# First two weight units multiplied feature block by feature block, with the shift columns on TensorE

### What is the reference?

```python
cond = jax.nn.silu(c)
for i in range(DEPTH):
    mod = (cond @ ada_w[i] + ada_b[i])[:, None, :]
    sh1, sc1, g1, sh2, sc2, g2 = jnp.split(mod, 6, axis=-1)
    h = rms_norm(x) * (1.0 + sc1) + sh1
    proj = h @ w_in[i]
    z, xs, bm, cm, dt_raw, u, v = jnp.split(proj, splits, axis=-1)
    ...
```

### What does the change do?

Loads: after the first modulation block comes x, after the second come the first two weight units, into two buffers of their own (`first_raw`, placed where z and v will be), then modulation blocks 2 to 7. Their high and low parts have their own places too. The sh1 half of each modulation block is laid out with inputs on the partitions, and TensorE multiplies it with a column form of silu(c) (`ccol`), eight matmuls of one column for each block; VectorE reduces only the sc1 half and adds the biases column by column. ScalarE writes `hT` for a pair of blocks as soon as its two blocks are modulated, and TensorE multiplies each pair of blocks for both units, between the shift products of later blocks. The dt products come after both units. The core of the diff:

```diff
-START = KD
+START = KD - AHEAD
...
+        first_raw = [place(f"first_raw{n}", [P, UNIT], at=a)[0] for n, a in enumerate((at_z, at_v))]
+        first_high, _ = place("first_high", [P, UNIT], F32R, at=at_u)
+        first_low, _ = place("first_low", [P, UNIT], F32R, at=at_z)
...
+            if n == 0:
+                return first_high[:], first_low[:]
...
 
             sp.dma_start(condb[:], c_in[0].partition_broadcast(P)).then_inc(c_landed, 16)
             sp.dma_start(params_sb[:], params).then_inc(small_landed, 16)
-            for k in range(START):
+            for k in range(KD):
 
                 load(k - START, ada_first[k])
-                if k == 1:
+                if k == 0:
                     for t in range(NT):
                         sp.dma_start(x[:, t], x_in[0, t * P:(t + 1) * P, :]).then_inc(x_landed, 16)
+                if k == 1:
+                    sp.dma_start(first_raw[0][:], win_units[0, 0]).then_inc(first_landed0, 16)
+                    sp.dma_start(first_raw[1][:], win_units[0, 1]).then_inc(first_landed1, 16)
 
             for layer in range(LAYERS):
-                for i in range(AHEAD):
+                for i in range(AHEAD) if layer else range(AHEAD, 2 * AHEAD):
                     load(first_win[layer] + i, win_units[layer, i])
                 if layer:
                     sp.wait_ge(x_done, 2)
...
 
             act.wait_ge(c_landed, 16)
             act.activation(condb[:], condb[:], ACT.Silu).then_inc(cond_ready, 1)
+            act.wait_ge(small_landed, 16)
+            act.activation(ccol, ccol, ACT.Silu).then_inc(cond_ready, 1)
             act.wait_ge(consts, 1)
-            act.wait_ge(small_landed, 16)
             act.wait_ge(x_landed, 16 * NT)
             norm = 0
             for layer in range(LAYERS):
...
                 if layer == 0:
                     root_mean(norm)
                     hi(g0)
-                    hi(g0 + 1)
+                    for b in range(4):
+                        act.wait_ge(xT_ps, b + 1)
+                        act.wait_ge(split_done, 2 * b + 2)
+                        for k in (2 * b, 2 * b + 1):
+                            ins = act.activation(hT[:, k], B[4 + b][:, k % 2 * SEQ:k % 2 * SEQ + SEQ], ACT.Identity, bias=mod[:, SH1, k:k + 1], scale=mod[:, SC1, k:k + 1])
+                        ins.then_inc(hT_done, 1)
+                        act.wait_ge(hT_done, b + 1)
+                        act.activation(hTh[:, 2 * b:2 * b + 2], hT[:, 2 * b:2 * b + 2], ACT.Copy).then_inc(hTh_done, 1)
+                        if b == 0:
+                            hi(g0 + 1)
+                    hi(g0 + 2)
                 else:
                     hi(g0)
                     hi(g0 + 1)
                     root_mean(norm)
-                turned_hi(2 * layer)
+                    turned_hi(2 * layer)
                 norm += 1
                 def gated_high(b):
...
             def unit(n, turn):
                 pe.wait_ge(split_done, START + n + 1 + RING * turn)
 
+            def first_units():
+
+                def shift(k):
+                    pe.wait_ge(landed[k % RING], 16 * (k // RING + 1))
+                    if k >= 2:
+                        pe.wait_ge(split_done, k - 1)
+                    for kk in range(KD):
+                        ins = pe.matmul(B[2 + k % 2][:, k:k + 1], raw[:, k % RING, kk * P:kk * P + P], ccol[:, kk:kk + 1], start=(kk == 0), stop=(kk == KD - 1), skip_group_check=True)
+                    ins.then_inc(sh_ps, 1)
+
+                def products(k):
+                    for n in range(AHEAD):
+                        if k == 0:
+                            pe.wait_ge(first_split, n + 1)
+                        h, l = whl(n, KD)
+                        for c in range(2):
+                            ins = three(B[n][:, c * SEQ:c * SEQ + SEQ], 1, k == KD - 1, h[:, k, c * P:c * P + P], l[:, k, c * P:c * P + P], hTh[:, k], hTl[:, k])
+                        if k == KD - 1:
+                            ins.then_inc(gemm_done, 1)
+
+                pe.wait_ge(cond_ready, 2)
+                shift(0)
+                shift(1)
+                turn_x(0)
+                for n in range(AHEAD):
+                    pe.matmul(B[n][:], zeros[0:1, 0:P], zeros[0:1, :], start=True, stop=False, skip_group_check=True)
+                shift(2)
+                shift(3)
+                for b in range(4):
+                    pe.wait_ge(hTl_done, b + 1)
+                    products(2 * b)
+                    products(2 * b + 1)
+                    if b < 2:
+                        shift(2 * b + 4)
+                        shift(2 * b + 5)
+
             def whl(n, k):
                 return (w.rearrange("p (k n) -> p k n", k=k) for w in pair_of(n))
...
                 ins.then_inc(gb_ps, 1)
 
             pe.wait_ge(consts, 1)
-            turn_x(0)
+            first_units()
 
             for layer in range(LAYERS):
                 if layer:
...
                 for i in range(WIN):
                     if i >= 2:
                         pe.wait_ge(proj_evac, WIN * layer + i - 1)
-                    if i < 8 or 12 <= i < 16:
+                    if layer == 0 and i < AHEAD:
+                        pass
+                    elif i < 8 or 12 <= i < 16:
                         turned(g0 + i, B[i % 2], h_ready(8 * layer) if i == 0 else None)
                     else:
                         natural(g0 + i, 0, lambda t: B[i % 2][:, t * PANEL:(t + 1) * PANEL], hTh, hTl, NT)
...
 
             dve.wait_ge(consts, 1)
             dve.wait_ge(cond_ready, 1)
-            for k in range(START):
+            dve.wait_ge(small_landed, 16)
+            scale_bias = abcol[:, SC1 * KD:SC1 * KD + KD]
+            link(dve.tensor_scalar(scale_bias, scale_bias, 1.0, None, ALU.add))
+
+            def first_low_part(b):
+                dve.wait_ge(hTh_done, b + 1)
+                dve.tensor_tensor(hTl[:, 2 * b:2 * b + 2], hT[:, 2 * b:2 * b + 2], hTh[:, 2 * b:2 * b + 2].bitcast(F32), ALU.subtract).then_inc(hTl_done, 1)
+
+            for k in range(KD):
                 dve.wait_ge(landed[k % RING], 16 * (k // RING + 1))
-                for seg in (SH1, SC1):
-                    ins = dve.tensor_tensor_reduce(raw[:, k % RING, seg * D:seg * D + D], raw[:, k % RING, seg * D:seg * D + D], condb[:], 1.0, 0.0, ALU.mult, ALU.add, mod[:, seg, k:k + 1])
-                ins.then_inc(split_done, 1)
-                if k == 5:
+                half = raw[:, k % RING, D:2 * D]
+                link(dve.tensor_tensor_reduce(half, half, condb[:], 1.0, 0.0, ALU.mult, ALU.add, mod[:, SC1, k:k + 1]))
+                ins = dve.tensor_tensor(mod[:, SC1, k:k + 1], mod[:, SC1, k:k + 1], scale_bias[:, k:k + 1], ALU.add)
+                if k == KD - 1:
+                    ins.then_inc(mod_done, 2)
+                dve.wait_ge(sh_ps, k + 1)
+                dve.tensor_tensor(mod[:, SH1, k:k + 1], B[2 + k % 2][:, k:k + 1], abcol[:, SH1 * KD + k:SH1 * KD + k + 1], ALU.add).then_inc(split_done, 1)
+                if k == 1:
                     normalise(0, 0)
                     normalise(0, 1)
-            lo(first_win[0])
-            dve.wait_ge(small_landed, 16)
-            dve.wait_ge(split_done, START)
-            dve.tensor_tensor(mod[:, 0:2].rearrange("p a k -> p (a k)"), mod[:, 0:2].rearrange("p a k -> p (a k)"), abcol[:, 0:2 * KD], ALU.add).then_inc(mod_done, 2)
+                    lo(0)
+                if k == 2:
+                    lo(1)
+                if k > 2 and k % 2:
+                    first_low_part(k // 2 - 1)
+            first_low_part(3)
+            lo(2)
 
             norm = 0
             for layer in range(LAYERS):
...
```

More of the change, by code:

```diff
@@ L202, in hybrid_trunk @@
         slots, _ = place("slots", [P, P])
-        params_sb, _ = place("params_sb", [P, LAYERS * (SMALL + SEG * KD)])
+        params_sb, _ = place("params_sb", [P, LAYERS * (SMALL + SEG * KD) + KD])
+        ccol = params_sb[:, LAYERS * (SMALL + SEG * KD):]
         pcol = params_sb[:, 0:LAYERS * SMALL].rearrange("p (l n) -> p l n", l=LAYERS)
-        abcol = params_sb[:, LAYERS * SMALL:]
+        abcol = params_sb[:, LAYERS * SMALL:LAYERS * (SMALL + SEG * KD)]
         mod, _ = place("mod", [P, LAYERS * SEG, KD])
@@ L228, in hybrid_trunk @@
         ada_landed = [sem(f"ada_landed{s}") for s in range(2)]
-        (hi_done, split_done, gemm_done, ada_used, mod_done, consts, c_landed, small_landed,
+        (first_landed0, first_landed1, first_split, sh_ps, hi_done, split_done, gemm_done, ada_used, mod_done, consts, c_landed, small_landed,
          cond_ready, x_landed, rms_done, xn_ready, xT_ps, hT_done, hTh_done, hTl_done, ws_landed, wsT_ps,
@@ L239, in hybrid_trunk @@
          fn_landed, out_done, stored) = [sem(n) for n in (
-            "hi_done split_done gemm_done ada_used mod_done consts c_landed small_landed "
+            "first_landed0 first_landed1 first_split sh_ps hi_done split_done gemm_done ada_used mod_done consts c_landed small_landed "
```

(24 more changed lines are left out.)

### What does the profiler show before the change?

How to read it: one execution, slowest core, us unless ns; L and a number is a source line. 1 busy time by engine, 2 the same in 40 slices (tenths; PEclk the granted TensorE clock), 3 DMA queues, 4 the chain that set the end, 5 groups by cost and what they waited for, 6 DMA issues and landing times.

```text
span 1461.0 us, 20902 instructions
## 1 busy us (share of the span) xinstructions
PE 1358.4 (93%) x7844; PEld 1169.3 (80%) x7848; DVE 1226.0 (84%) x1371; ACT 931.4 (64%) x930; POOL 52.6 (4%) x51
## 2 busy tenths in 40 slices
PE   0998998999998998998899999999999999999994
PEld 0988986899996988976788878788787887878773
DVE  6698779877775788786788998989989899898996
ACT  2557554433434566553567887778877788777884
POOL 0003100000000004101000000000000000000000
PEclk9899999999999999999899999999999999999998
DMA  9667536577883729443399999999999999999991
GB/s 370 230 240 264 213 130 244 193 297 294 310 322 121 306 89 348 143 135 112 144 356 366 372 409 384 365 365 384 409 382 370 366 376 409 382 365 357 399 421 71
DMA packets 71703, 431.52 MB, mean 295 GB/s; under 512 B 9600, under 2 KB 12096, under 8 KB 25408
## 3 DMA queue, kind: packets, MB, share of 16 engines
q1 hardware_dynamic: 69216, 426.12, 75.5%
q10 hardware_dynamic: 2400, 4.23, 0.9%
HBM read 429.24 MB, written 1.08 MB: 295 GB/s over the span
## 4 chain that ended last, share of the span: by engine, by line
PE 60%; DVE 25%; issue 5%; ACT 5%; DMA 4%; SPq 0%; DVEq 0%; ACTq 0%
PE bank L792 16%; PE bank L794 15%; PE bank L793 15%; DVE wl L1653 11%; DVE wl L1218 3%; ACT wh L717 2%; PE bank L1079 2%; PE bank L1109 2%; DMA adaw<-in_ada_w 2%; PE bank L1110 2%; DVE adaw L1227 2%; PE bank L1124 1%; PE bank L894 1%; DVE xbc L1417 1%; ACT wh L504 1%
## 5 line engine op out<-in xcount | busy, mean ns | idle before, releaser
L1653 DVE TENSOR_TENSOR wl<-raw,wh 128x2048 fp32r<-128x2048 f32 x261 | 593.2, 2290 | 51.7 <-ACT wh L717 51.1
L717 ACT ACTIVATE wh<-raw 128x2048 fp32r<-128x2048 f32 x261 | 494.9, 1912 | 59.6 <-PE bank L794 59.5
L1218 DVE TENSOR_TENSOR wl<-raw,wh 128x2048 fp32r<-128x2048 f32 x92 | 212.7, 2312 | 79.4 <-ACT wh L504 79.1
L504 ACT ACTIVATE wh<-raw 128x2048 fp32r<-128x2048 f32 x92 | 175.9, 1915 | 127.5 <-PE bank L794 85.1
L792 PE MATMUL bank<-wh,hTh 128*128 128x256 f32 x608 | 174.0, 286 | 1.7 <-DVE hTl L1246 1.7
L793 PE MATMUL bank<-wl,hTh 128*128 128x256 f32 x608 | 171.6, 282 | 0.0
L794 PE MATMUL bank<-wh,hTl 128*128 128x256 f32 x608 | 171.6, 282 | 0.0
L1109 PE MATMUL bank<-wh,jobs 128*128 128x512 f32 x352 | 143.9, 409 | 4.3 <-DVE wl L1653 3.3
L792 PE MATMUL bank<-wh,jobh 128*128 128x512 f32 x352 | 142.9, 406 | 2.6 <-DVE wl L1653 2.4
L794 PE MATMUL bank<-wh,jobl 128*128 128x512 f32 x352 | 138.8, 394 | 0.0
L793 PE MATMUL bank<-wl,jobh 128*128 128x512 f32 x352 | 138.7, 394 | 0.0
(11 more groups left out here) (314 smaller groups left out, 2424.6 us busy)
## 6 DMA issues: line engine op xcount, KB each, us to landing
raw<-in_moe_units SPq DMA_DIRECT2D x264, 1024.0 KB, 7.2
raw<-in_win_units SPq DMA_DIRECT2D x40, 1024.0 KB, 9.2
adaw<-in_ada_w SPq DMA_DIRECT2D x80, 512.0 KB, 5.0
raw<-in_dense_units SPq DMA_DIRECT2D x33, 1024.0 KB, 9.0
raw<-in_wout_units SPq DMA_DIRECT2D x16, 1024.0 KB, 4.9
raw<-in_ada_first SPq DMA_DIRECT2D x8, 1024.0 KB, 14.6
dec<-acs_rows_dram ACTq DMA_DIRECT2D x16, 256.0 KB, 7.0
x<-in_x SPq DMA_DIRECT2D x2, 512.0 KB, 10.3
```

Source lines behind the costliest of these rows:

```text
L504: act.activation(pair_of(n)[0], raw[:, slot(n)], ACT.Copy).then_inc(hi_done, 1)
L717: act.activation(pair_of(n)[0], raw[:, slot(n)], ACT.Copy).then_inc(hi_done, 1)
L1218: dve.tensor_tensor(l, raw[:, slot(n)], h.bitcast(F32), ALU.subtract).then_inc(split_done, 1)
L1653: dve.tensor_tensor(l, raw[:, slot(n)], h.bitcast(F32), ALU.subtract).then_inc(split_done, 1)
```

### How long did it take before?

| | before |
|---|---|
| device time, median of 3 (lowest, highest) | 1471.28 us (1463.03, 1472.09) |
| profiled execution, its time | 1463.05 us |
| its span | 1461.0 us |
| TensorE busy | 1358.4 us (93%) |
| VectorE busy | 1226.0 us (84%) |
| ScalarE busy | 931.4 us (64%) |
| HBM read | 429.24 MB, 295 GB/s over the span |

### Did it help?

The kernel needs nearly the same time, 0.37% more.

The changed kernel took 1475.83 us, the median of nine runs (1471.27 to 1478.70), and the kernel before 1471.19 us in the nine runs beside it (1463.03 to 1474.19). The ratio is 1.0037 with a 95% interval of 1.0021 to 1.0054: slower by about 5 us, 3 to 8 by the interval. The forecast was 2 us faster.

The account below looks back on a forecast made before the run. TensorE was taken to bound the kernel (93% busy). From 29, blocks 16, shifts 7 and hand-offs 2 gave 54, with dt products 57.6 against 57.96; 0 to -4 us, taken as -2: 1469 us, range 1461 to 1479.

Parts of the forecast that it names:

- The mechanism named: Opening: loads would let both units end near 43 us, saving about 11, but TensorE, now doing shift columns, would not keep up.
- The loads' side: Opening: last modulation block lands near 34 us, both units end near 43, saving about 11 us if TensorE kept up.
- the alternation: TensorE in the opening: light shifts alternate with dense products, 0.11 us a dense matmul at clock 0.98, 0.24 at 0.50.
- First products near 29: Opening: the sum of blocks, shifts and hand-offs starts from the first low part, near 29 us.
- A shift: One shift column of 16 instructions on TensorE: about 1.8 us, from the dt products' 32 instructions in 3.64 us.
- Four blocks of 24 products: Products of the first two units on TensorE: four blocks at about 4 us, 16 us in the sum.
- Four shifts 7, two waits for a low part 2: Opening, besides the products: four shifts take 7 us and two hand-offs 2, giving 54 us before the dt products.
- The low clock behind the dt products: After the dt products: a low clock recurs, clock 0.71 in the earlier stretch; named without a size of its own.
- The sign: Whole kernel: a gain, 0 to -4 us taken as -2; chance of faster by over 1% 0.06, within 1% 0.88.
- The 62 instructions in 7.0 us: Row of the kernel before, read as dense matmuls at 0.11 us each at clock 0.98.
- the 21 in 5.0 us: Row of the kernel before, read as dense matmuls at 0.24 us each at clock 0.50.
- The forecast's slower case: Opening: shifts hold the clock at 0.5, units end near 68, time 1484 us; chance of slower by over 1% 0.06.

### Why was the prediction wrong?

**Main cause.** Moving the shift columns to TensorE cost more than the early loads and the order by feature blocks brought. The kernel took 1475.83 us, 1.0037 of the kernel before, and in the opening TensorE came to the dt products, which stand behind the first two units, at 59.91 us. With the shift columns alone put back on VectorE it came to them at 46.27, 13.6 us sooner, and the kernel took 1464.08 us, 0.9974 of the kernel before. Without any shift products it came to them at 41.34. In the changed kernel TensorE is the limit there: VectorE stood idle 6.2 us at a time for a shift column, with all its own inputs there.

**The mechanism named was the right one, the direction was not.** The forecast was that the loads would allow the two units to end near 43 us, that TensorE would not keep up, and that light shifts and dense products would alternate at a mixed clock, so that nearly nothing was left of 11 us. The loads' side held (41.34 without shifts), and so did the alternation. The forecast then set 0 to 4 us of gain; measured was a loss of about 5 (3 to 8 by the interval). That 1475.83 us lies within the range of 1461 to 1479 says only that the range was wide.

**The terms that were mis-sized.** They go by the start of the dt products, forecast 54 us, measured 59.9.
- First products near 29: they started at 31.13. A shift (16 instructions) was priced at 1.8 us from the dt products, 32 instructions in 3.64 us, but those had run at the fast pace, behind 48 dense matmuls. The first four shifts run with nothing dense before them and took 3.5 us each (0.22 an instruction); VectorE waited 3.83 us for the third of them before it could go on.
- Four blocks of 24 products at about 4 us, 16 in all: 19.1. The sum took them as half slow. The first three were slow from end to end (5.3 us each). In the first two the pace rose only at about the end of the block, and then it was the next shifts that had it; the fourth, with no shifts between it and the third, took 3.3. With all shifts put ahead of the products the same four blocks took 13.7 us.
- Four shifts 7, two waits for a low part 2: 7.9 and 1.7, nearly right.
- The low clock behind the dt products, named and left out of the sum. The forecast compared the end of the dt products, 57.6, with 57.96, the end of unit 1 in the kernel before. There the low clock fell on unit 1, within the 57.96; now it falls on unit 2 (the third; they are numbered from 0), which took 7.3 us (63.40 to 70.72) instead of 5.8 (57.76 to 63.52). That is 1.6 us which the comparison doesn't see.

Together that is 5.6 us at the start of unit 2 (63.40 against 57.76) and 7.2 us at its end. The whole time moved by 3 to 8 us. The other versions agree: with the shifts on VectorE, unit 2 ended 6.4 us before that of the kernel before, and the interval of the whole time was -7.2 to -0.4; with all shifts ahead of the products it ended 2.8 us later, and the interval was -2.2 to +4.7.

**The step that failed** is the pricing of both kinds of work by rows that ran at the fast pace, or half at it, where in this order the slow pace comes with the order itself: 3.5 us for an early shift instead of 1.8, and 19.1 us for the four blocks instead of 16. The sign had little under it in any case. The forecast's own sum came to 57.6 against 57.96, a gain of 0.4 us, and the low clock put at nothing is worth 1.6 us by the same trace of the kernel before, where the unit behind the dt products took 7.3 us (50.45 to 57.76) and the next 5.8. With that term the sum is a loss of about 1 us, and nothing in it gives a gain of 2.

Two of its readings were loose. The 62 instructions in 7.0 us, from which it had 0.11 us a dense matmul, are half dt products; the dense ones alone, 29 in 3.3 us, give the same figure by luck. And the 21 in 5.0 us hold hand-offs between the pairs of feature blocks; start to start the slow products are 0.21 us apart, not 0.24. The forecast's slower case, with 1484 us (slow throughout: 5.7 us a block, 3.5 a shift), was therefore nearer for the first three blocks and the early shifts, and wrong for the last block and the late shifts, which ran fast.

The Trainium skill says in "TensorE: Matmul & The Clock Gate", section "What's actually happening", that "the default state is throttled, and activity releases the throttle". The runs agree: the transposes of x, which run before any dense matmul, take 0.23 us each (16 in 3.67), those of `wsraw` behind dense work 0.13 (8 in 1.03).

### What carries over to other kernels?

Work that TensorE "has time for" in an opening that waits for loads is priced at the pace it will have there: here a group of one-column matmuls took 3.5 us before any dense work and 2.0 behind it, and it left the next 24 dense matmuls at 5.3 us, where a block at the fast pace takes 2.9 (24 at 0.12). Don't weave light matmuls between dense blocks on the critical path; give them to an engine that idles, which here brought the kernel to 0.9974 of the kernel before, or put them together at one end, which took the products from 19.1 us to 13.7 and the kernel back to the time of the kernel before (1.0009, interval 0.9985 to 1.0032). When a change has two parts, price each alone: the early loads with the block order were worth 6.4 us at the end of unit 2, and the shift columns on TensorE cost 13.6.

### What did the runs show of the hardware?

- In this opening the pace follows the work of the stretch before, not the present one: 32 light instructions in 3.93 us right behind slow products (24 in 5.3), and slow products right behind those fast shifts, twice in a row.
- A wait of 2.65 us did no harm. With the shifts on VectorE, TensorE stood idle that long between dense blocks and went on at 0.12 us a matmul. Whether a wait as long as the two shifts with their hand-off (4.8 us) would is not shown.
- The granted clock column was 1.00 in all stretches of the changed kernel before 36.4 us, where matmuls of 256 columns came every 0.21 us. With all shifts put ahead of the products it was 1.00 from the first product to the end of unit 2, while the pace changed from 0.21 to 0.12. The Trainium skill warns that such records have been unreliable, in "TensorE: Matmul & The Clock Gate", section "Seeing it yourself". Its section "Wait — 56ns, not 53.3ns?" has back-to-back matmuls of N columns start every N / 1.2 GHz when cold, that is at the lower clock; for 256 columns that makes an estimate of 0.213 us, and the slow products in the trace come every 0.21.
- The slow spell behind the dt products (16 columns, 32 instructions in 3.64 us) isn't certain: it came in the kernel before and in the changed one (clock 0.71 in both), with the shifts on VectorE (the unit behind took 7.3 us) and without shift products, but with all shifts put ahead unit 2 ran at the fast pace (51 matmuls in 5.90 us). What decides it was not tried.
- Filler matmuls of 256 columns between the one-column matmuls kept the pace once it was fast (the next 26 products in 3.07 us) but did not raise it in the 21 us before the first dense block.
